# A transformer layer on eight cores: an earlier weight split, a moved exponential, a moved table load, and eight warm-up products fewer

**Trace summary.** The page is one execution under the profiler, slowest core; times in us unless marked ns, Lnnn a source line. Parts: engine busy times, 40 slices in busy tenths (PEclk is TensorE's granted clock), DMA queues, the critical chain, the costliest instruction groups (busy, mean ns, idle before and its releaser), DMA issues.

```text
span 319.2 us, 5154 instructions; the slowest of 8 cores (318.2 to 319.2 us)
## 1 busy us (share of the span) xinstructions
PE 307.3 (96%) x1886; PEld 268.2 (84%) x1886; DVE 191.9 (60%) x295; ACT 189.2 (59%) x282; POOL 128.7 (40%) x88
## 2 busy tenths in 40 slices
PE   6999999999999999999999998999999999999990
PEld 6778999998899999889989997888888888888880
DVE  2580566443656363325566325477999988888836
ACT  4563965545636923447455727755977777877720
POOL 4955731638567487553604994940000000000000
PEclk9999999999999999999999999999999999999997
DMA  6998650041883743834244799993899999999901
GB/s 181 311 341 240 238 145 3 1 131 51 177 200 103 127 72 109 219 130 137 72 129 135 202 287 245 282 302 134 249 314 345 338 348 343 291 331 338 329 2 67
DMA packets 18770, 63.85 MB, mean 200 GB/s; under 512 B 2480, under 2 KB 2480, under 8 KB 18744
## 3 DMA queue, kind: packets, MB, share of 16 engines
q1 hardware_dynamic: 18744, 63.51, 66.1%
HBM read 62.94 MB, written 0.56 MB: 199 GB/s over the span
## 4 chain that ended last, share of the span: by engine, by line
PE 90%; DVE 3%; DMA 3%; SPq 1%; ACT 1%; POOL 1%; issue 1%; DVEq 0%; ACTq 0%; POOLq 0%
PE ps L1154 25%; PE ps L1156 24%; PE ps L1155 24%; PE ps L1341 4%; PE ps L1324 3%; DMA x_raw<-xt 3%; PE ps L1176 3%; PE ps L1292 2%; PE ps L1293 2%; PE ps L1198 1%; PE ps L1175 1%; POOL w_lo L734 1%; SPq L632 1%; PE ps L1403 1%; DVE x_t L971 1%
## 5 line engine op out<-in xcount | busy, mean ns | idle before, releaser
L734 POOL TENSOR_TENSOR w_lo<-raw,w_hi 128x1024 fp32r<-128x1024 f32 (+1 forms) x23 | 55.2, 2411 | 30.5 <-ACT w_hi L780 30.5
L1154 PE MATMUL ps<-w_hi,x_t 128*128 128x256 f32 (+1 forms) x216 | 61.5, 285 | 0.6 <-POOL w_lo L734 0.6
L1156 PE MATMUL ps<-w_hi,x_t 128*128 128x256 f32 (+1 forms) x216 | 60.7, 281 | 0.0
L1155 PE MATMUL ps<-w_lo,x_t 128*128 128x256 f32 (+1 forms) x216 | 60.4, 280 | 0.0
L1154 PEld LDWEIGHTS ps<-w_hi,x_t 128*128 128x128 f32 x216 | 40.8, 189 | 1.0 <-POOL w_lo L734 0.8
L1155 PEld LDWEIGHTS ps<-w_lo,x_t 128*128 128x128 f32 x216 | 40.8, 189 | 0.2
L1156 PEld LDWEIGHTS ps<-w_hi,x_t 128*128 128x128 f32 x216 | 40.7, 188 | 0.0
L1154 PE MATMUL ps<-x_t,w_hi 128*128 128x512 f32 x96 | 39.7, 413 | 0.3 <-DVE x_t L971 0.3
L1156 PE MATMUL ps<-x_t,w_lo 128*128 128x512 f32 x96 | 37.8, 394 | 0.0
L1155 PE MATMUL ps<-x_t,w_hi 128*128 128x512 f32 x96 | 37.8, 394 | 0.0
L780 ACT ACTIVATE w_hi<-raw 128x1024 fp32r<-128x1024 f32 (+1 forms) x29 | 30.0, 1055 | 11.5 <-PE ps L1156 7.5
(11 more groups left out here) (143 smaller groups left out, 691.5 us busy)
## 6 DMA issues: line engine op xcount, KB each, us to landing
raw<-w_gu SPq DMA_DIRECT2D x18, 512.0 KB, 9.9
raw_late<-w_gu SPq DMA_DIRECT2D x17, 512.0 KB, 10.8
raw<-w_feat SPq DMA_DIRECT2D x10, 512.0 KB, 4.6
raw_more<-w_gu SPq DMA_DIRECT2D x9, 512.0 KB, 11.9
raw_more<-w_down SPq DMA_DIRECT2D x9, 512.0 KB, 11.4
raw<-w_out SPq DMA_DIRECT2D x8, 512.0 KB, 4.2
raw<-w_down SPq DMA_DIRECT2D x7, 512.0 KB, 12.4
raw<-w_q SPq DMA_DIRECT2D x6, 512.0 KB, 6.0
```

Source lines behind the costliest of these rows:

```text
L734: pool.tensor_tensor(lo, raw, hi.bitcast(F32), ALU.subtract).then_inc(lo_pool, 1)
L1154: pe.matmul(dst, w[0], v[0], start=first, stop=False)
L1155: pe.matmul(dst, w[0], v[1], start=False, stop=False)
L1156: return pe.matmul(dst, w[1], v[0], start=False, stop=last)
```

**Starting point.**

- three timed runs: 322.32, 324.01, 339.47 us (median 324.01)
- the profiled execution: 321.07 us
- span of its cores, first to last instruction: 318.2 to 319.2 us (the profile shows core 1, 319.2)
- mean granted TensorE clock of the cores: 0.992 to 0.996
- busy share of the span: PE, weight loads, DVE, ACT, POOL: 96%, 84%, 60%, 59%, 40%
- the chain that ended last, by engine: PE 90%, DVE 3%, DMA 3%

**Computes.**

```python
def reference(x, w_in, f_bias, conv_w, w_out, rel_bias, ln1_g, ln1_b, w_gate, w_up, w_down,
              ln2_g, ln2_b):
    for layer in range(DEPTH):
        mix = hybrid_mixer(x, w_in[layer], f_bias[layer], conv_w[layer], w_out[layer], rel_bias)
        x = layer_norm(DN_ALPHA * x + mix, ln1_g[layer], ln1_b[layer])
        ffn = swiglu_ffn(x, w_gate[layer], w_up[layer], w_down[layer])
        x = layer_norm(DN_ALPHA * x + ffn, ln2_g[layer], ln2_b[layer])
    return x

def swiglu_ffn(x, w_gate, w_up, w_down):
    return (jax.nn.silu(x @ w_gate) * (x @ w_up)) @ w_down
```

**Modification.** It has five parts. The first half of the first value weight has its slot free after `kstart 3` instead of after `kstart 7`, and so is split four steps earlier; the second half stays. `gu 0 0` may be split from `soft 11` on instead of from the last value tile on, and `norm 11` moves from behind `copy 16` to behind `v 2 7`, ahead of its evacuation. `gu 1 3` may not be split before `silu 0`. The eight warm-up products behind the second pair of transposes are gone. The first gate chunk waits for the high part of x1 alone, and for the low part only ahead of its third matmul. Silu's table is loaded behind the third high part of x1 instead of behind the square root.

```diff
-WARM_START, WARM_LN, WARM_TURNS = 44, 56, (10, 8, 0, 0)
+WARM_START, WARM_LN, WARM_TURNS = 44, 56, (10, 0, 0, 0)
...
+            if kind == 2 and t == ST - 1:
+                s.append(("norm", HEADS - 1))
...
-            s += [("turn", n), ("copy", n)] + [("norm", HEADS - 1)] * (n == 16) + [("mixsplit", 4)] * (n == 22)
+            s += [("turn", n), ("copy", n)] + [("mixsplit", 4)] * (n == 22)
...
-    free = [(started if i < 2 else -1, ("own", i)) for i in range(SLOTS_EARLY)]
+    free = [((steps.index(("kstart", 3)), started, -1, -1)[i], ("own", i)) for i in range(SLOTS_EARLY)]
...
         if u[:2] == ("gu", 0):
-            return steps.index((("v", 2, ST - 1), ("copy", 18), ("pv", 18), ("copy", 21))[u[2]])
+            return steps.index((("soft", HEADS - 1), ("copy", 18), ("pv", 18), ("copy", 21))[u[2]])
         if u[:2] == ("gu", 1) and u[2] < 2:
             return steps.index((("pv", 22), ("mix", 5))[u[2]])
+        if u == ("gu", 1, 3):
+            return steps.index(("silu", 0))
...
                     act.activation(std[:, 0:1], mv[:, 1:2], ACT.Sqrt, bias=eps_t[:, 0:1]).then_inc(ln_std, 1)
-                    if n == 0:
-
-                        act.activation(table_t[:, :], eps_t[:, :], ACT.Silu)
-
...
                        .then_inc(x1_hi, 1)
+                    if part == 2:
+
+                        act.activation(table_t[:, :], eps_t[:, :], ACT.Silu)
...
                     split_ready(INDEX["gu", g, part])
-                    if g == 0:
+                    if g == 0 and part:
                         pe.wait_ge(x1_lo, part + 1)
...
                     for j in range(2):
                         k = 2 * part + j
-                        op = product(ps[:, g % 3, :], (act_hi[:, k, :], act_lo[:, k, :]),
-                                     chunk(weight("gu", g, part), j, HALF), k == 0, k == KC - 1)
+                        x, w = (act_hi[:, k, :], act_lo[:, k, :]), chunk(weight("gu", g, part), j, HALF)
+                        if g or k:
+                            op = product(ps[:, g % 3, :], x, w, k == 0, k == KC - 1)
+                            continue
+
+                        pe.wait_ge(x1_hi, 1)
+                        pe.matmul(ps[:, 0, :], x[0], w[0], start=True, stop=False)
+                        pe.matmul(ps[:, 0, :], x[0], w[1], start=False, stop=False)
+                        pe.wait_ge(x1_lo, 1)
+                        pe.matmul(ps[:, 0, :], x[1], w[0], start=False, stop=False)
```

**Estimate beforehand.** TensorE, busy 96% of the span, was taken as the bound. Gains of 0.7 + 1.2 + 0.4 = 2.3 us took the profiled 321.07 to 318.8; the timed median was put at 320.3 us, range 318.4 to 323.2.

**Effect.** Change in run time: -0.55%.

| | before | changed |
|---|---|---|
| median, ten executions each | 322.54 us | 321.13 us |
| ratio | | 0.9945 [0.9924, 0.9966] |
| profiled execution (span) | 321.07 (319.2) | 320.9 (319.1) |
| spans of the eight cores | 318.2 to 319.2 | 315.9 to 319.1 |

The change saves 0.55% by the ratio, 1.8 us of 322.5, with 2.3 forecast. By the bound of 2% that is no change. In some executions two or four of the cores ran at a lower granted clock: ratios and the times given for the experiments leave such executions out, the medians by stage leave such cores out, and the mean span of cores 0 to 3, which nearly always kept their clock, stands beside the time.

What follows compares the result with a forecast made beforehand.

Steps and rivals of the forecast that it cites:

- The first value weight: Near 35 us: splitting its first half earlier removes TensorE's wait for the second half; gain 0.7 us, carried through.
- Rival (b): The start's 0.7 us is absorbed before 192 us, or the split's data lands later; saving 1.6 us, chance 0.12.
- The gate split and the exponential: Near 194 us: moving both before value tile 7's evacuation frees ScalarE for step 16's copy; gain 1.2 us, slack 0.4.
- Rival (c): At 192 us: head 11's exponential ends late, and tile 7's evacuation with it; saving 1.1 us, chance 0.05.
- The warm-ups: Near 216 us: removing eight products, with the first gate product needing only the high part, gains 0.42 us.
- rival (d): Near 216 us: without the eight warm-ups the clock falls from 2.4 to 1.2 GHz; slower than before, chance 0.03.
- Silu's table: Before the fourth copy of the normalised rows: the moved load costs nothing, cover 0.1 to 0.2 us, bounds 0 and 0.3.
- The splits of group 1 and later: Feed-forward part: moving them one step later costs nothing; slack 0.3 becomes 0.2 us, cover at the end 4.3.
- The sum: Whole kernel: gains of 0.7, 1.2 and 0.4 us make 2.3 us off the profiled execution, giving 318.8.
- Rival (a): Feed-forward part: the table load or late hidden-chunk splits make TensorE wait; saving 1.0 us, chance 0.16.

Runs made afterwards that it cites:

- e3: Changed kernel with gate chunk 0's split and head 11's exponential back behind the last value tile; lowest time 321.37 us, no ratio.
- e11: The same kernel as e3, measured a second time; lowest time 321.89 us, no ratio.
- e4: Changed kernel with the eight warm-up products put back behind the second transposes; 319.91 us, ratio 0.9963 to the kernel before.
- e1: Changed kernel with only the later place of group 1's fourth split (`gu 1 3`) undone; 318.53 us, ratio 0.9918 to the kernel before.
- e10: Kernel before with only the later place of group 1's fourth split (`gu 1 3`) added; cores 0 to 3 were 0.8 us slower than before.
- e5: Changed kernel with half 20 split behind group 9's hidden copy and half 21 behind the last Silu; 318.98 us, ratio 0.9926 to the kernel before.
- e7: Changed kernel with Silu's table loaded behind the square root again; 319.06 us, ratio 0.9935 to the kernel before.
- e8: Changed kernel with the low part of output-weight unit 7 on VectorE instead of GpSimd; 319.68 us in one execution.
- e12: Changed kernel with group 1's fourth split (`gu 1 3`) placed behind `ht 0` instead of `silu 0`; lowest time 323.51 us.
- e6: Changed kernel loading only half of groups 5 and 6's gate and up weights, 2 MB less, result partly wrong; ratio 0.9905 to the kernel before.

**Why the prediction was right, and where it was not.**

The timed median, 321.13 us, lies in the forecast range around 320.3, but in part by luck: gains a little larger than forecast met a loss that was put at nothing. In the profiled execution, for which the sum was made, 321.07 became 320.90 and not 318.8, and the span 319.1 and not 316.9.

- **The first value weight: right, a little small.** 0.7 forecast, 0.90 measured, carried unchanged to 192 us. The wait and the pitch gave 0.81; another 0.10 is the first product after the wait, which took twice its pitch. Rival (b) fell, though the data did land 2 us later than taken: there was room for it.
- **The gate split and the exponential: right in size.** 1.2 forecast, 1.23 + 0.09. The slack was smaller: 0.4 us were forecast with an ordinary length for VectorE's low part, and 0.15 was left, since the part took 2.70. Rival (c) fell, with less to spare than forecast. What reaches the end is not shown (e3, e11).
- **The warm-ups: right.** 0.42 forecast, 0.50 measured; the clock held (1.00 from 213 to 217 us) and rival (d) fell. The two edits need each other: the high-part edit alone gains nothing (e4).
- **Silu's table: right.** Cover of 0.1 to 0.2 forecast, 0.2 measured, no wait. The Trainium skill, "ScalarE: Activation LUTs", section "What ACT_TABLE_LOAD costs", adds a drain of about 1.38 us; here the load begins 0.01 behind the third copy and the next copy 1.40 behind the load's start, so at this place, too, no second part is seen.
- **The splits of group 1 and later: this step failed.** It said: "The loads that reuse the buffers start about 1 us later relative to PE. At the end VectorE's last split is done at 304.55 and PE uses it from 308.90, 4.3 us of cover, so this costs nothing." The cover was read at the consumer of the last split. The waits come earlier, at what is queued behind the splits on ScalarE: the hidden copy of group 9 behind half 20 and the Silu of group 10 behind half 21. There the cover was 2.4 and 2.0 us, and the change moved the landings by 2.4 and 2.7 against PE. Both parts of it do this (each figure from one execution). The gains alone (e1) took 0.8 and 1.6, as the loads come forward with PE only in part, and the rule alone (e10) 1.6 and 2.4; they do not simply add. It measured +0.7 in the median, up to 1.7, where nothing was forecast.
- **The sum.** 2.3 forecast; 2.6 to 2.7 gained, 0.7 given back on the median core of one execution; the ratio over all of them gives 1.8. Rival (a) had the effect, a part given back in the feed-forward part, and the wrong place and cause: neither the table load nor the first hidden splits, but the last ones.

What stays open: why about 1 us at the head of the stream becomes 1.7 (e10 against before) to 2.4 us (changed kernel against e1) in the landing of half 20, and how much of it is chance, as e5, with the changed kernel's program up to there, landed it 2.7 us earlier; why the loss is nearly absent on the chip of e5, e7 and e8; what the gate split and the exponential bring at the end; and why the K products end 1 to 2 us later on single cores. The last was seen on cores of the kernels with the early value-weight split and not in those without, but on too few to tell.

**What to carry to other kernels.**

An edit that speeds up the bound engine uses up cover behind it (here 0.8 and 1.6 us for a lead of 2.5). Look for the smallest cover at each *in-order queue*, not at the consumer: an operation that nobody needs yet, but that waits for a DMA, stalls everything queued behind it. Issue its load earlier (e1), or put the urgent copy ahead of it (e5, which cost 0.4 in the next stage and whose gain was not shown). Where the DMA share is 1.0, a load issued late stays late (e10, e12). A spread between cores that do the same work is a sign of such a race, and one execution is not enough to size it.

**What the runs showed of the hardware.**

- **Two subtractions, one on VectorE and one on GpSimd, do not run side by side.** The low part on VectorE takes 1.23 alone. It took 2.70 on all eight cores of the changed kernel. On core 1 it started at 189.48 while GpSimd ran until 191.10, and ended 1.08 after GpSimd; GpSimd kept its 4.78 for two. In e8 the order was turned, and GpSimd took 3.40 for 2.4. Twice more in e8 VectorE's part overlapped work of GpSimd, by 0.5 and 0.2 (1.53 and 1.32), and both times it, too, ended 1.08 after that. The one that starts second seems to wait until the other ends. The Trainium skill, "SBUF — State Buffer", section "SBUF: two separate sides", says so: a VectorE operation with two SBUF inputs and a GpSimd operation that reads SBUF take a shared port pair as a whole, and the loser blocks. The traces agree, in both orders. My prediction gave the part its ordinary length; by this rule it had to end about 1.1 after GpSimd's second part.
- **A load's time to landing grows with what is queued ahead of it.** 512 KB took 3.9 us at 220 us on core 1 of the changed kernel and 20.6 at 281.5, with the DMA share at 0.99 to 1.03 from 230 to 300 us. In e6, with 2 MB less ahead of it, half 20 took 13.0 (median of the cores) where it took 19.0.
